# Expert outputs of a mixture-of-experts layer: stored one row per choice, or added by the scatter into one row per token

## The chip, the cores and the metric

The kernel runs on one core of a Trainium2 chip. The metric is the device time of one execution in microseconds, the median of several runs. A core has five engines with instruction queues of their own: TensorE (PE; its weight loads are shown as PEld), VectorE (DVE), ScalarE (ACT), GpSimd (POOL) and SyncE (SP). Sixteen DMA engines move data between HBM and the on-chip memory SBUF. Plain transfers are issued here from SP (queue q1) and ACT (q10), indirect ones, with a row index per partition, from POOL (q0).

## The reference

One encoder layer over 2048 tokens of 1024 channels in float32. After the attention half comes a mixture of experts: each token picks 2 of 32 experts, each expert being a SwiGLU of width 512, and the two results are weighted, summed, scaled per channel and added to the residual. A final RMSNorm ends it.

```
y_rows = lax.map(expert_block, (x_rows, blk_e)).reshape(rows, d)
picked = y_rows[dest].reshape(n, TOP_K, d)
out = jnp.einsum('nk,nkd->nd', topw.astype(h.dtype), picked)
...
x = x + gt2[:, None] * hier_moe(h, ...)
return rms_norm(x, g_final)
```

## The kernel before, in words

Four parts follow one another: modulation rows, first norm, projections and attention (to about 1215 us of the profile); gates and merge (to 1785 us); output projection, residual, second norm and router (to 2030 us); then the routing tables, the experts and a last stage. Every float32 matmul is made of three products of rounded parts ("hi" and "lo"), so ACT makes the hi part of each operand and DVE or POOL the lo part.

**Start of the attention part.** POOL clears a few tiles with memsets (lines 763 to 772), signals `attn_consts` and then makes the first lo tile (line 749), for which PE waits. SP's function `step` issues, for each of 128 tile steps, the attention outputs and the load of a 96 KB weight piece two pieces ahead.

**Routing tables.** DVE sorts the 4096 (token, choice) pairs into blocks of 128 rows, one expert per block; the last operations (lines 1524 to 1531) write `scatter_idx`, the flat pair number of each row, and `gather_idx`, the token number (the pair number shifted right by one). Unused rows point at padding. `pair_w[128, 16, 2]` holds the weights of the two choices of each token. The signal `tables_ready` lets POOL gather the first block.

**Experts.** There are 49 blocks here (49 scatters in the profile). For block g, POOL gathers 128 token rows (`gather_block`, line 832) by an indirect DMA into one buffer `xg`, PE transposes it (line 1866), does gate and up (line 1876, 48 matmuls), transposes the hidden rows, and does down (line 1887, 24 matmuls). In PE's order, `turn_rows(g+1)`, `down(g-1)`, `turn_hidden(g)` and `gate_up(g+1)` make one turn of the loop. ACT copies the result from PSUM to `y_sb` (`rows_out`, line 1107), and POOL writes its rows by an indirect DMA to `y_d[4096 + pad, 1024]`, one row per (token, choice) (`scatter_block`, line 839). Then POOL waits for that write (`y_out`), frees `y_sb` (`y_free`) and goes on. Each expert's weights, 12 pieces of 512 KB, come through a ring of six buffers on SP's queue; ACT (lines 1078, 1092) and DVE (lines 1538, 1547) split them, and a buffer is loaded again as soon as DVE is done with it. The gate and up weights have two halves in `gu`, for the expert at work and the next one. Two or more blocks of one expert in a row need no new weights.

**Last stage.** SP waits for the last lo part of the last expert, loads two broadcast rows `gt2b`, `gfb` and the residual of the first four token tiles (`xl`), waits for `experts_done`, and loads for each of 16 tiles both rows of each token (`yp`, 1 MB). Per tile ACT weighs the first row (`weigh`, line 1151), DVE adds the weighted second (1595), multiplies by `gt2b` (1596), adds `xl` (1597), ACT squares and sums (1169); after four tiles DVE and ACT make the reciprocal root (1601, 1155, 1605) and DVE scales the tile (`finish`, line 1609); SP stores it. Buffers go round in fours (`ROUND`), results in eights.

```
def scatter_block(g):
    nc.gpsimd.tensor_copy(si[:], scatter_idx[:, ds(g, 1)]).then_inc(sem("si_ready"), 1)
    pool.wait_ge(sem("si_ready"), g + 1)
    pool.wait_ge(sem("y_ready"), g + 2)
    pool.sem_inc(sem("row_dmas"), 1)
    nc.gpsimd.indirect_dma_start(y_d, ..., y_sb[:], None).then_inc(sem("y_out"), 16)
```

Of the kernel before, what the change touches and what calls it, by code (L numbers as in the profile page):

```python
# [9 lines left out]
I32 = mybir.dt.int32  # L10
ALU = mybir.AluOpType
# [5 lines left out]
P = 128  # L17
# [27 lines left out]
LAG = ROUND + 1  # L45
# [61 lines left out]
def body(nc, A, out, ctx):  # L107
# [9 lines left out]
    h2_d = dram("h2_d", [SEQ + PAD_ROWS // 2, D])  # L117
    y_d = dram("y_d", [2 * SEQ + PAD_ROWS, D])
# [60 lines left out]
    rden = m2("rden", [P, 2])  # L179
    assert m2.at <= top_start, (m2.at, top_start)  # L180
# [48 lines left out]
    gather_idx = tables("gather_idx", [P, MAX_BLOCKS + 2], I32)  # L229
# [66 lines left out]
    idx_f = m6("idx_f", [P, MAX_BLOCKS])  # L296

# [18 lines left out]
    assert m8.at <= nc.sbuf_usable_end, (m8.at, nc.sbuf_usable_end)  # L316
    m9 = Plan(tables.at)
    yp = [m9(f"yp{r}", [P, 2, D]) for r in range(ROUND)]
    acc = m9("acc", [P, 2 * ROUND, D])
    sq3 = m9("sq3", [P, D])  # L320
    ssq3 = m9("ssq3", [P, ROUND])
    ms3 = m9("ms3", [P, ROUND])
    rms3 = m9("rms3", [P, ROUND])
    rstd3 = m9("rstd3", [P, ROUND])

    assert m9.at <= ring_at
# [3 lines left out]
    xl = [early(f"xl{r}", [P, D]) for r in range(ROUND)]  # L330
# [117 lines left out]
    def _(sp):  # L448
# [145 lines left out]
        for k in range(KD):  # L594
# [6 lines left out]
            if k == 3:  # L601
# [4 lines left out]
                sp.dma_start(h2_d[SEQ:SEQ + PAD_ROWS // 2, :], zero_rows[:]).then_inc(sem("pads_out"), 16)  # L606
# [18 lines left out]
        sp.wait_ge(sem("pads_out"), 16)  # L625
# [49 lines left out]
        yv = y_d[0:2 * SEQ, :].rearrange("(t p two) n -> p t two n", p=P, two=2)  # L675
# [3 lines left out]
        def x1_in(t, r):  # L679
            sp.dma_start(xl[r][:], x1v[:, ds(t, 1)].rearrange("p a n -> p (a n)")).then_inc(sem(f"slot_in{r}"), 16)  # L680

        def outputs_in(t, r):
            sp.dma_start(yp[r][:], yv[:, ds(t, 1)].rearrange("p a two n -> p (a two) n")).then_inc(sem(f"slot_in{r}"), 16)

        def last_out(t, r):
            sp.wait_ge(sem("out_ready"), t + 1)
            sp.dma_start(ov[:, ds(t, 1), :].rearrange("p a n -> p (a n)"), acc_row(t)).then_inc(sem(f"out_stored{r}"), 16)

        for r in range(ROUND):
            sp.sem_inc(sem(f"out_stored{r}"), 16)  # L690
            x1_in(r, r)
        sp.wait_ge(sem("experts_done"), 1)
        for r in range(ROUND):
            outputs_in(r, r)

        def last_round(q, more):
            for r in range(ROUND):
                t = ROUND * q + r
                if more:
                    sp.wait_ge(sem("acc_ready"), t + 1)  # L700
                    outputs_in(t + ROUND, r)
                    x1_in(t + ROUND, r)
                if not isinstance(t, int) or t >= LAG:
                    last_out(t - LAG, (r - LAG) % ROUND)

        last_round(0, True)
        last_round(1, True)
        with sp.Fori(2, TT // ROUND - 1) as q:
            last_round(q, True)
        last_round(TT // ROUND - 1, False)  # L710
        for t in range(TT - LAG, TT):
            last_out(t, t % ROUND)
        for r in range(ROUND):
            sp.wait_ge(sem(f"out_stored{r}"), 16 * (TT // ROUND + 1))
# [1244 lines left out]
```

## Time and profile before

| what | value |
|---|---|
| time, median of 3 runs (lowest to highest) | 3124.01 us (3118.61 to 3124.83) |
| span of the profiled execution, first to last instruction | 3118.3 us |
| busy: PE, PEld, DVE, ACT, POOL | 89%, 75%, 53%, 48%, 27% |
| moved by DMA | 464.97 MB, mean 149 GB/s |
| first gather of the experts, last scatter issued | 2079.8 us, 3019.9 us |
| first load of the last stage, end of the span | 3023.4 us, 3118.3 us |

The span lies 0.3 us under the lowest of the three times; no other time of that execution is listed. Times in the views are in us from the start of the span, durations in us unless marked ns. A row of the timeline has start, duration, engine, line, operation, output and inputs, count and, in brackets, the idle time before and what ended it. "SPq" and "ACTq" are instructions that issue DMAs; their duration is that of the issue. In the table of stretches the figures behind each stretch are its length, the busy time of PE, PEld, DVE, ACT and POOL (with counts), the granted share of TensorE's clock, the share of time that the 16 DMA engines were busy, and GB/s.

### The profile page before, as it was taken

The numbers are of one execution on the slowest core, as the hardware profiler recorded it, in microseconds if no ns is written. First come the engines' busy times: TensorE is split into PE (matmuls) and PEld (weight loads), VectorE is DVE, ScalarE is ACT, GpSimd is POOL, SyncE is SP. The second block draws the span as 40 slices with busy tenths as digits, with TensorE's granted clock in tenths as the row PEclk, the third lists the DMA queues.
The fourth block names the chain that finished last, engine by engine and source line by source line (L and its number), as shares of the span: only waits on it lengthen the run. The fifth ranks groups of instructions, "written<-read, shape, count | busy, mean of one in ns | idle before, by whom it ended". The sixth has DMA issues, their size and how long they took to land.

```text
span 3118.3 us, 50716 instructions
## 1 busy us (share of the span) xinstructions
PE 2776.9 (89%) x14227; PEld 2329.9 (75%) x14229; DVE 1649.0 (53%) x3053; ACT 1484.1 (48%) x2593; POOL 826.3 (27%) x619
## 2 busy tenths in 40 slices
PE   8899999999999994799999889939999999999950
PEld 2399999999888873688787678827777787878740
DVE  3555655556677775312211143466856735375858
ACT  2455666767444442332322232226755634365744
POOL 1244444554322110244444311101111111111110
PEclk9999999999999995899999999959999999999985
DMA  7500000000000004543333354347977846376978
GB/s 267 191 23 26 26 23 23 26 24 25 21 19 14 10 11 159 174 139 102 120 119 120 115 190 161 125 167 281 374 265 271 311 152 222 141 294 235 383 291 323
DMA packets 205441, 464.97 MB, mean 149 GB/s; under 512 B 40054, under 2 KB 97398, under 8 KB 203340
## 3 DMA queue, kind: packets, MB, share of 16 engines
q1 hardware_dynamic: 186380, 403.49, 36.6%
q0 software_dynamic: 14400, 52.44, 4.4%
q10 hardware_dynamic: 4608, 8.39, 0.7%
q8 instruction: 28, 0.46, 0.1%
q14 instruction: 25, 0.20, 0.0%
HBM read 387.75 MB, written 76.50 MB: 149 GB/s over the span
## 4 chain that ended last, share of the span: by engine, by line
PE 71%; DVE 9%; issue 7%; DMA 6%; ACT 4%; DVEq 1%; ACTq 1%; SPq 1%; POOL 0%; POOLq 0%
PE bank L1682 14%; PE bank L1876 12%; PE bank L1791 6%; PE S_ps L1791 4%; PE bank L1804 4%; DMA sb_w_in<-in_w_gate_up 4%; PE E_ps L1791 3%; PE O_ps L1747 3%; PE S_ps L1887 3%; PE S_ps L1730 3%; PE E_ps L1887 3%; PE S_ps L1728 3%; PE bank L1648 2%; PE E_ps L1714 2%; PE S_ps L1804 1%
## 5 line engine op out<-in xcount | busy, mean ns | idle before, releaser
L1876 PE MATMUL bank<-sb_gu,sb_x_hiT 128*128 (+1 forms) x1568 | 496.9, 398 | 19.4 <-DVE sb_x_loT L1552 18.8
L749 POOL TENSOR_TENSOR sb_h_lo<-sb_hT,sb_h_hi 128x1024 fp32r<-128x1024 f32 x128 | 336.9, 2632 | 611.7 <-ACT sb_h_hi L865 611.7
L1682 PE MATMUL bank<-sb_w_hi,sb_h_hi 128*128 (+1 forms) x1024 | 401.8, 392 | 16.3 <-issue 9.0
L1876 PEld LDWEIGHTS bank<-sb_gu,sb_x_hiT 128*128 128x128 f32 x1568 | 295.3, 190 | 85.4 <-issue 21.6
L1682 PE MATMUL bank<-sb_w_hi,sb_h_lo 128*128 (+1 forms) x1024 | 344.6, 337 | 0.0
L1682 PE MATMUL bank<-sb_w_lo,sb_h_hi 128*128 (+1 forms) x1024 | 343.8, 336 | 0.0
L1538 DVE TENSOR_TENSOR sb_gu<-sb_w_in,sb_gu 128x1024 f32 (+1 forms) x256 | 303.6, 1223 | 56.5 <-ACT sb_gu L1078 51.6
L788 POOL TENSOR_TENSOR sb_g_lo<-sb_g_raw,sb_g_hi 128x1408 fp32r<-128x1408 f32 x66 | 217.7, 3321 | 409.3 <-ACT sb_g_hi L970 409.3
L1078 ACT ACTIVATE sb_gu<-sb_w_in 128x1024 f32 (+1 forms) x256 | 262.7, 1057 | 126.6 <-DMA sb_w_in<-in_w_gate_up 111.6
L1876 PE MATMUL bank<-sb_gu,sb_x_loT 128*128 (+1 forms) x784 | 309.8, 395 | 0.0
L1682 PEld LDWEIGHTS bank<-sb_w_hi,sb_h_hi 128*128 128x128 f32 x1024 | 193.9, 189 | 32.0 <-issue 20.4
L936 ACT ACTIVATE sb_eT<-E_ps 128x512 f32<-128x512 f32 (+1 forms) x160 | 108.5, 678 | 209.1 <-PE E_ps L1714 209.1
L945 ACT ACTIVATE sb_e_sb<-sb_e_sb,sb_o_row 128x256 f32<-128x256 f32 (+1 forms) x320 | 173.5, 545 | 62.9 <-DVE sb_snk L1315 59.3
L1682 PEld LDWEIGHTS bank<-sb_w_lo,sb_h_hi 128*128 128x128 f32 x1024 | 194.4, 190 | 10.4
L865 ACT ACTIVATE sb_h_hi<-sb_hT 128x1024 fp32r (+1 forms) x128 | 195.7, 1529 | 12.6 <-DVE sb_hT L1213 11.5
L1682 PEld LDWEIGHTS bank<-sb_w_hi,sb_h_lo 128*128 128x128 f32 x1024 | 193.0, 188 | 0.0
L1876 PEld LDWEIGHTS bank<-sb_gu,sb_x_loT 128*128 128x128 f32 x784 | 149.0, 190 | 33.5
L829 POOL COPY sb_gi<-sb_gather_idx 128x1 int32 (+1 forms) x51 | 17.3, 340 | 564.7 <-PE S_ps L1866 520.8
L1547 DVE TENSOR_TENSOR sb_dn_lo<-sb_w_in,sb_dn_hi 128x1024 fp32r<-128x1024 f32 x128 | 148.2, 1221 | 7.9 <-ACT sb_dn_hi L1092 7.9
L1299 DVE TENSOR_TENSOR sb_e_sb<-S_ps,sb_mask_dil 128x512 f32<-128x512 f32 x96 | 66.4, 692 | 153.3 <-PE S_ps L1728 153.3
L913 ACT ACTIVATE sb_qk_raw<-bank 128x256 f32<-128x256 f32 (+1 forms) x128 | 51.0, 398 | 173.1 <-PE bank L1682 173.1
L1304 DVE TENSOR_REDUCE sb_mx<-sb_e_sb 128x2 f32<-128x512 f32 (+1 forms) x160 | 126.6, 791 | 7.7
(337 smaller groups left out, 6033.2 us busy)
## 6 DMA issues: line engine op xcount, KB each, us to landing
sb_w_in<-in_w_gate_up SPq DMA_DIRECT2D x256, 512.0 KB, 5.4
sb_w_in<-in_w_expert_down SPq DMA_DIRECT2D x128, 512.0 KB, 5.6
sb_g_raw<-in_w_gb SPq DMA_DIRECT2D x66, 704.0 KB, 4.1
sb_wada<-in_w_ada SPq DMA_DIRECT2D x24, 1024.0 KB, 7.6
sb_yp<-y_d SPq DMA_DIRECT2D x16, 1024.0 KB, 6.8
sb_w_raw<-in_w_qkv SPq DMA_DIRECT2D x128, 96.0 KB, 1.9
sb_x_round<-in_x SPq DMA_DIRECT2D x4, 2048.0 KB, 12.6
mT_d<-sb_mg ACTq DMA_DIRECT2D x32, 256.0 KB, 2.0
```

Source lines behind the costliest of these rows:

```text
L749: nc.gpsimd.tensor_tensor(h_lo[c][:], tile_src(g, T), h_hi[c][:].bitcast(F32), ALU.subtract).then_inc(sem("h_lo_ready"), 1)
L788: nc.gpsimd.tensor_tensor(g_lo[c][:, cols], g_raw[j][:], g_hi[c][:, cols].bitcast(F32), ALU.subtract).then_inc(sem("g_lo_ready"), 1)
L865: nc.scalar.activation(h_hi[c][:], hT[:, :, ds(tok, P, step=dilation(g))], ACT.Copy).then_inc(sem("h_hi_ready"), 1)
L945: last = nc.scalar.activation(e_sb[u][:, h, 0:w], e_sb[u][:, h, 0:w], ACT.Exp, bias=row[:, h, HD:HD + 1], scale=SCALE, accum_out=row[:, h, ...
L1078: nc.scalar.activation(gu[:, ds(gu_row(e, 0, k), 1), :], w_in[slot][:].rearrange("p (a n) -> p a n", a=1), ACT.Copy).then_inc(sem("gu_hi_r ...
L1538: nc.vector.tensor_tensor(gu[:, ds(gu_row(e, 1, k), 1), :], raw, gu[:, ds(gu_row(e, 0, k), 1), :].bitcast(F32), ALU.subtract).then_inc(sem ...
L1547: nc.vector.tensor_tensor(dn_lo[:, k, :], w_in[(KD + k) % RING][:], dn_hi[:, k, :].bitcast(F32), ALU.subtract).then_inc(sem("dn_lo_ready"), 1)
L1682: last = nc.tensor.matmul(bank[c][:, 0:PASS_COLS].rearrange("p (a m) -> p a m", a=1), x[c][:, k, :], w[:, ds(row + k, 1), :], start=(k == ...
L1791: last = nc.tensor.matmul(PS[4 * c + dst][:].rearrange("p (a n) -> p a n", a=1), w[:, col:col + P], x, start=first and a == 0, stop=last_k ...
L1804: last = nc.tensor.matmul(PS[2 * c + j][:], x[c][:, k, :], w[:, k, j * 512:(j + 1) * 512], start=(k == 0 and a == 0), stop=(k == KD - 1 an ...
L1876: last = nc.tensor.matmul(PS[j][:].rearrange("p (a n) -> p a n", a=1), x[:, k, :], gu[:, ds(gu_row(e, part, k), 1), j * DE:(j + 1) * DE], ...
L1887: last = nc.tensor.matmul(PS[4 + j][:], x[:, k, :], w[:, k, j * 512:(j + 1) * 512], start=(k == 0 and a == 0), stop=(k == KE - 1 and a == 2))
```

## The change

- `y_d` goes; in its place stands an accumulator `acc_d[2048 + 128, 1024]` in HBM, one row per token, and `w_d[4096 + 128, 1]` with the weights. SP clears the accumulator from a zeroed tile `zero_t` (a new POOL memset of 128x1024 before `attn_consts`): 16 stores of 512 KB in the first four steps of each of the four attention groups, and at the first of them also 512 KB and 512 B of padding.
- One more DVE operation in the routing tables makes `row_idx`, the token number or a padding row of its own, used for gather and scatter both; the padding rows of `h2_d` double.
- Before the first block ACT stores `pair_w` into `w_d` (elements of 8 bytes).
- In the expert loop POOL fetches the 128 weights of the next block by one more indirect DMA (`weights_in`); ACT scales by them in `rows_out`, which now waits for them; the scatter adds to the accumulator in place of storing (`compute_op=ALU.add`).
- Last stage: SP loads the whole residual (`xl`, 8 MB in four loads) when `half_free` says that the unused half of `gu` is free, then, after `experts_done`, the accumulator (8 loads of 1 MB, into the other half). POOL multiplies each tile by `gt2b`, DVE adds `xl`, ACT squares, and the root and scaling go by pairs of tiles. Loops are written out; nothing is reused.

```
+            sp.dma_start(acc_d[n * P:(n + 1) * P, :], zero_t[:]).then_inc(sem("zeroed"), 16)
...
-        for q in qst:
+        for q in (*qst, zero_t):
             ch(nc.gpsimd.memset(q[:], 0.0))
...
+        link(nc.vector.scalar_tensor_tensor(row_idx[:], scatter_idx[:], -float(SEQ), token_i[:], ALU.add, ALU.max))
...
-            nc.gpsimd.indirect_dma_start(y_d, bass.IndirectOffsetOnAxis(ap=si[:, 0:1], axis=0), y_sb[:], None).then_inc(sem("y_out"), 16)
+            nc.gpsimd.indirect_dma_start(acc_d, bass.IndirectOffsetOnAxis(ap=si, axis=0), y_sb[:], None, compute_op=ALU.add).then_inc(sem("y_out"), 16)
+
+        def weights_in(g):
+
+            nc.gpsimd.tensor_copy(wi, scatter_idx[:, ds(g, 1)]).then_inc(sem("wi_ready"), 1)
+            pool.wait_ge(sem("wi_ready"), g + 1)
+            pool.sem_inc(sem("row_dmas"), 1)
+            nc.gpsimd.indirect_dma_start(w_row[:], None, w_d, bass.IndirectOffsetOnAxis(ap=wi, axis=0)).then_inc(sem("w_in"), 16)
...
+        pool.wait_ge(sem("zeroed"), 16 * ZEROED)
+        pool.wait_ge(sem("w_out"), 16)
+        weights_in(0)
         with pool.Fori(1, total) as g:
             pool.wait_ge(sem("xgT_done"), g + 2)
             gather_block(g + 2)
             scatter_block(g - 1)
+            weights_in(g)
             pool.wait_ge(sem("y_out"), 16 * g)
             pool.sem_inc(sem("y_free"), 1)
...
+        pool.wait_ge(sem("rows_in"), 112)
+        for t in range(TT):
+            pool.wait_ge(sem(ACC_IN[t // 2][0]), ACC_IN[t // 2][1])
+            nc.gpsimd.tensor_tensor(acc[:, t, :], acc[:, t, :], gt2b[:], ALU.mult).then_inc(sem("gated_rows"), 1)
...
+            act.wait_ge(sem("w_in"), 16 * (g + 1))
             for j in range(2):
-                last = nc.scalar.activation(y_sb[:, j * 512:(j + 1) * 512], PS[4 + j][:], ACT.Copy)
+                last = nc.scalar.activation(y_sb[:, j * 512:(j + 1) * 512], PS[4 + j][:], ACT.Copy, scale=w_row[:, 0:1])
...
+        act.dma_start(w_d[0:2 * SEQ, :].rearrange("(t p two) a -> p t (two a)", p=P, two=2), pair_w[:], allow_slow_non_contiguous=True).then_inc(sem("w_out"), 16)
...
                     down_high(g, e, 16)
+                    act.sem_inc(sem("half_free"), 1)
...
         sp.wait_ge(sem("dn_lo_ready"), KE * E)
...
+        sp.wait_ge(sem("half_free"), 1)
+        for r in range(4):
+            sp.dma_start(xl[:, 4 * r:4 * r + 4, :], x1v[:, 4 * r:4 * r + 4]).then_inc(sem(f"slot_in{r}"), 16)
+        sp.wait_ge(sem("experts_done"), 1)
+        for r in range(PAIRS):
+            sp.dma_start(acc[:, 2 * r:2 * r + 2, :], accv[:, 2 * r:2 * r + 2]).then_inc(sem(ACC_IN[r][0]), 16)
+        for t in range(TT):
             sp.wait_ge(sem("out_ready"), t + 1)
+            sp.dma_start(ov[:, t, :], acc[:, t, :]).then_inc(sem("out_stored"), 16)
...
+            nc.vector.tensor_tensor(acc[:, t, :], acc[:, t, :], xl[:, t, :], ALU.add).then_inc(sem("acc_ready"), 1)
...
+            for t in (2 * r, 2 * r + 1):
+                nc.vector.scalar_tensor_tensor(acc[:, t, :], acc[:, t, :], rstd3[:, t:t + 1], gfb[:], ALU.mult, ALU.mult).then_inc(sem("out_ready"), 1)
```

## Rows read from the trace of the kernel before

**Rows 1.** The page: DMA in 40 equal slices of the span.
```profile
DMA  7500000000000004543333354347977846376978
```
**Rows 2.** Waits in total, 2060 to 3020 us: us, times, longest.
```profile
ACT sb_gu L1078 <- DMA sb_w_in<-in_w_gate_up: 111.6, 141, 28.5
```
**Rows 3.** Table of stretches: two with a new expert each block, one without, last stage.
```profile
2183.00:2261.00 78.00, 74.11 (x336) 60.21 (x336) 66.62 (x65) 60.32 (x72) 13.68 (x16) 0.98 0.98 374
...
2578.00:2610.00 32.00, 32.00 (x152) 26.47 (x151) 14.40 (x16) 12.65 (x17) 5.01 (x8) 1.00 0.41 143
2884.00:2962.00 78.00, 73.79 (x340) 59.68 (x340) 67.91 (x65) 61.54 (x74) 14.98 (x17) 1.00 1.00 383
...
3028.00:3092.00 64.00, 0.00 (x0) 0.00 (x0) 57.96 (x52) 33.80 (x44) 0.00 (x0) 0.50 1.00 388
```
**Rows 4.** Timeline, end of the experts and start of the last stage.
```profile
3010.22 0.33 SPq L674 DMA_DIRECT2D sb_gt2b<-mod_rows  x1
...
3019.86 0.99 POOL L839 DMA_INDIRECT y_d<-sb_y_sb,sb_si  x1 [10.76 <-ACT sb_y_sb L1107]
3023.35 1.97 SPq L683 DMA_DIRECT2D sb_yp<-y_d  x4
...
3029.49 1.28 DVE L1595 SCALAR_TENSOR_TENSOR sb_acc<-sb_yp,sb_pair_w,sb_acc 128x1024 f32<-128x1024 f32 x1 [19.30 <-ACT sb_acc L1151]
```
**Rows 5.** Groups by line and form, 3004 us to the end: busy us, mean ns, idle.
```profile
L1609 DVE SCALAR_TENSOR_TENSOR sb_acc<-sb_acc,sb_rstd,sb_gfb 128x1024 f32 x8 | 10.2, 1280 | 0.4 <-DVE sb_rstd L1605 0.4
...
L1597 DVE TENSOR_TENSOR sb_acc<-sb_acc,sb_xl 128x1024 f32 x8 | 9.8, 1225 | 0.3
...
L1151 ACT ACTIVATE sb_acc<-sb_yp,sb_pair_w 128x1024 f32 x8 | 9.2, 1146 | 10.2 <-DMA out<-sb_acc 8.0 <-issue 2.1
...
L1092 ACT ACTIVATE sb_dn_hi<-sb_w_in 128x1024 fp32r<-128x1024 f32 x4 | 3.9, 1066 | 0.0
```
**Rows 6.** Timeline, the last scalings of the last stage.
```profile
3109.98 4.87 DVE L1609 SCALAR_TENSOR_TENSOR sb_acc<-sb_acc,sb_rstd,sb_gfb 128x1024 f32<-128x1024 f32 x4
```
**Rows 7.** One line's instructions, L797: duration ns min/median/max, first and last start.
```profile
L797 POOL TENSOR_TENSOR sb_m_lo<-sb_m_in,sb_m_hi x16: 2343/2400/2410, 1792.8 to 1998.8; 128x1024 fp32r<-128x1024 f32 x16
```
**Rows 8.** Timeline of the merge: POOL and DVE operations that overlap.
```profile
1213.71 3.29 POOL L788 TENSOR_TENSOR sb_g_lo<-sb_g_raw,sb_g_hi 128x1408 fp32r<-128x1408 f32 x1 [64.00 <-ACT sb_g_hi L970]
1214.03 3.52 DVE L1378 TENSOR_TENSOR sb_wsum<-sb_wsum 128x512 f32<-128x512 f32 x1
...
1217.69 0.69 DVE L1380 TENSOR_TENSOR sb_oa<-sb_wsum 128x512 f32<-128x512 f32 x1
```
**Rows 9.** One line's instructions, L1299 (an input in PSUM).
```profile
L1299 DVE TENSOR_TENSOR sb_e_sb<-S_ps,sb_mask_dil x96: 691/692/694, 158.7 to 802.0; 128x512 f32<-128x512 f32 x96
```
**Rows 10.** Timeline of POOL in one turn of the expert loop.
```profile
2578.28 0.99 POOL L839 DMA_INDIRECT y_d<-sb_y_sb,sb_si  x1 [5.12 <-ACT sb_y_sb L1107]
2588.80 0.18 POOL L829 COPY sb_gi<-sb_gather_idx 128x1 int32 x1 [9.53 <-PE S_ps L1866]
```
**Rows 11.** DMA issues: queue, operation, count, median us to landing.
```profile
sb_xg<-h_d,sb_gi POOLq DMA_INDIRECT x51, 7.6
y_d<-sb_y_sb,sb_si POOLq DMA_INDIRECT x49, 3.4
```
**Rows 12.** Timeline, start of the attention part.
```profile
137.34 0.99 POOL L764 MEMSET sb_qst<- 128x512 f32 x2 [10.83 <-DVE sb_hT L1213]
...
141.89 0.66 PE L1682 MATMUL bank<-sb_w_hi,sb_h_hi 128*128 128x384 f32 x1 [9.05 <-issue]
```
**Rows 13.** Timeline, end of the routing tables and first block.
```profile
2075.95 0.28 DVE L1526 SCALAR_TENSOR_TENSOR sb_idx_f<-sb_tab,sb_pad_id 128x64 f32<-128x64 f32 x1
...
2089.04 0.60 ACT L1100 ACTIVATE sb_x_hiT<-bank 128x512 fp32r<-128x512 f32 x1 [2.47 <-PE S_ps L1866]
```
**Rows 14.** Timeline of SP's queue, first loads: elements of 4 bytes.
```profile
0.83 0.46 SPq L473 DMA_DIRECT2D sb_c_col<-in_c  x1
...
3.86 5.65 SPq L484 DMA_DIRECT2D sb_pos_i<-in_positions  x1
```

More of the change, by code:

```diff
@@ L179, in body @@
     rden = m2("rden", [P, 2])
+    zero_t = m2("zero_t", [P, D])
     assert m2.at <= top_start, (m2.at, top_start)
@@ L316, in body @@
     assert m8.at <= nc.sbuf_usable_end, (m8.at, nc.sbuf_usable_end)
+    assert (E - 1 + 1) % 2 == 0 and 2 * KD == TT and 2 * DE == D
+    acc = Plan(gu_at)("acc", [P, TT, D])
+    xl = Plan(gu_at + TT * D * 4)("xl", [P, TT, D])
     m9 = Plan(tables.at)
-    yp = [m9(f"yp{r}", [P, 2, D]) for r in range(ROUND)]
-    acc = m9("acc", [P, 2 * ROUND, D])
     sq3 = m9("sq3", [P, D])
[L321 to L326, printed above, removed]
+    ssq3 = m9("ssq3", [P, TT])
+    ms3 = m9("ms3", [P, TT])
+    rms3 = m9("rms3", [P, TT])
+    rstd3 = m9("rstd3", [P, TT])
+    assert m9.at <= gu_at
     early = Plan(ring_at)
@@ L500, in _, with zero_rows_out @@
             piece(n, n % 2)
+        def zero_rows_out(T):
+            n = 4 * (T // TILES_PER_GROUP) + T % TILES_PER_GROUP
+            sp.wait_ge(sem("attn_consts"), 1)
+            sp.dma_start(acc_d[n * P:(n + 1) * P, :], zero_t[:]).then_inc(sem("zeroed"), 16)
+            if n == 0:
+                sp.dma_start(acc_d[SEQ:SEQ + P, :], zero_t[:]).then_inc(sem("zeroed"), 16)
+                sp.dma_start(w_d[2 * SEQ:2 * SEQ + P, :].rearrange("(a n) b -> a (n b)", a=1), zero_t[0:1, 0:P]).then_inc(sem("zeroed"), 16)
         def step(T, c, gs, loads):
             g = gs[4]
+            if isinstance(T, int) and T < STEPS and T % TILES_PER_GROUP < 4:
+                zero_rows_out(T)
             if g is not None:
@@ L685, in last_out @@
-        def last_out(t, r):
-            sp.wait_ge(sem("out_ready"), t + 1)
[L687 to L704, printed above, removed]
@@ L1625, in _, with total_row @@
-        last_round(0)
-        last_round(1)
-        with dve.Fori(2, TT // ROUND) as q:
-            last_round(q)
-        finish(TT - LAG, ROUND - 1)
-        means(TT // ROUND - 1)
-        inverse_roots(TT // ROUND - 1)
-        for r in range(ROUND):
-            finish(TT - ROUND + r, r)
+        def total_row(t):
+            dve.wait_ge(sem("gated_rows"), t + 1)
+            dve.wait_ge(sem(f"slot_in{t // 4}"), 16 * (MOD_LOADS + OUT_LOADS + 1))
+            nc.vector.tensor_tensor(acc[:, t, :], acc[:, t, :], xl[:, t, :], ALU.add).then_inc(sem("acc_ready"), 1)
@@ L1636, in _ @@
+        for t in range(TT):
+            total_row(t)
+            if t >= 2 and t % 2 == 0:
+                means(t // 2 - 1)
+            elif t >= 3:
+                finish(t // 2 - 1)
+        means(PAIRS - 1)
+        finish(PAIRS - 1)
     @block.tensor
```

135 lines of the change are left out of this document (42 added, 93 removed).

## Prediction

> **What bounds the kernel now.** I went from the page to the stages the change touches. The page's DMA slices [rows 1] say where the DMA engines are near full: not in the attention part (under a tenth), but in slices 29 and 38 of 40, in the experts (9), and in the last (8). The waits of the experts [rows 2] name what is late there: for 141 of the 256 gate and up pieces ACT stood waiting for the weight's DMA. The table of stretches [rows 3] separates two kinds of experts' time. Where every block has a new expert (2183 to 2261, 2884 to 2962) the DMA engines are busy 0.98 to 1.00 of the time at 374 and 383 GB/s and PE has gaps (74 of 78 us); where one expert has several blocks (2578 to 2610) DMA is at 0.41 and PE is full. A block is 84 matmuls and transposes (48, 24, 8 and 4), so the 336 of the first stretch are 4 blocks of 19.5 us, and the 152 of the other kind come at 17.7 us a block. The first kind is bound by bytes, the second by PE.
>
> The last stage [rows 4]: the first tile pairs are loaded at 3023.4, DVE starts at 3029.5, the span ends at 3118.3. The fourth stretch of [rows 3] shows DVE busy 58 of 64 us and the DMA engines at 1.00: both bound it. A tile costs DVE four operations of 1.22 to 1.28 us, two of which are in [rows 5], and the same sizes for lines 1595 and 1596: 5.0 us, 80 us for 16. The last scaling ends at 3109.98 + 4.87 = 3114.85 [rows 6]; its store takes until 3118.3, 3.45 us.
>
> **Last stage, step by step.** Removed: the load of a second row per token (8 MB), ACT's weighing, two of DVE's four operations. Added: POOL's multiplication by `gt2b`. DVE keeps 16 additions of 1.22 and 16 scalings of 1.28 us, 40 us. POOL's operation has the size and the two SBUF inputs of line 797: 2.40 us with hardly a spread [rows 7], 38.4 us for 16. Were they side by side, the stage would be half as long. But [rows 8] shows the two engines at once: POOL holds 1213.71 to 1217.00; DVE's line 1378 (128x512, all operands in SBUF) begins inside, takes 3.52 us and ends 0.55 us after POOL, where line 1380 of the same size takes 0.69 alone. DVE did nothing until POOL was done. An operation that reads its first input from PSUM [rows 9] takes 691 to 694 ns in all 96 cases, in the stage where POOL's tiles run beside it. Both DVE operations of the new last stage have two SBUF inputs, and POOL's too. So I take POOL and DVE one after the other. 16 x 2.40 = 38.4; 15 DVE operations behind a POOL one, each 0.14 us shorter as in the row, 1.07 us = 16.1; the other 17 alone at 1.24 = 21.1; means and reciprocals about 2: 77.6 us. The Trainium skill, "SBUF — State Buffer", section "Who interferes with whom", says that a DVE instruction with two SBUF inputs contends with a GpSimd one that reads SBUF, and that the second to issue is blocked until the first is done; by its whole operations, without the overlap of 0.14 us, the sum would be 79.7 us. The row's 77.6 is used.
>
> When does it start? The residual is not loaded early: its loads stand in SP's queue behind the wait for the last lo part, so they go out where the first load of [rows 4] does, at 3010.2; `half_free` is set by then (ACT's last split precedes DVE's). Before, 3.1 MB went out there; now 9.4 MB (two broadcast rows, 8 MB). The last scatter, at 3019.9, shares the engines with them, and the accumulator's loads queue behind them on q1. At the 388 GB/s of the last stage [rows 3], 9.4 MB, the scatter's 0.5 and what it reads (0.5) take 27 us, from 3011.5 (about 1.3 us for the first bytes) to 3038.5, and the first accumulator load 2.7 more: POOL starts at 3041.2, in place of DVE at 3029.5. End: 3041.2 + 77.6 + 3.45 = 3122.3, against 3118.3: **+4 us**. The 16 MB less of loads buy nothing, since what replaces DVE's two operations is one on POOL that DVE must wait for. Bounds: side by side, POOL's 38.4 and DVE's 40 plus 3 start together but for one POOL operation: 3041.2 + 2.4 + 43 + 3.45 = 3090, -28 us; with start 3 us sooner or later and the sum at 79.7, +1 to +9.
>
> **Expert loop.** The scatter no longer stores 512 KB, it adds: the engines must also read 512 KB of the accumulator. Before shows no such transfer. Below: the read is hidden beside the write, 0; no gain, since no byte leaves the loop. Above: each of the 49 blocks pays one more 512 KB at 400 GB/s (the gathers' own size), 1.3 us: +64. Only where DMA is last does it count, and [rows 2] counts those: 141 waited pieces are 17.6 loads of eight; 17.6 x 1.3 = **+23 us**, which I take, as a read of a gather's size is the nearest row. The Trainium skill, "Collectives: The Full Stack", section "The bandwidth ceiling: the fold count and why AG ≠ RS ≠ AR", says that an add in the DMA datapath needs two source reads on one read ring and ran at half a copy's rate; my estimate by it is the same 1.3 us, and no run here shows it yet.
>
> POOL's turn: between the scatter's issue (2578.28) and the next gather's index copy it idles 9.53 us [rows 10], while the write lands in 3.4 us and the gather itself in 7.6 [rows 11], needed a turn (17.7 us) later. `weights_in` (an index copy of 0.3 us, a wait of 0.8, an issue of 1.0) goes there, between scatter and `y_out`: hidden, about 7 us remain for a slower add, then some 7 more of the gather's lead; uncovered, each us costs 49. The weights are due a block later, when `rows_out` runs; behind ACT's new wait for them stand the hidden rows' eviction and the next split, for which PE waits, so late weights would cost in full, but a turn is five times the store's 3.4 us: hidden. ACT's scaling makes 1146 ns of 1066 (lines 1151 and 1092 in [rows 5]), 0.16 us a block beside the DMA wait: 0, at most 8.
>
> **Start and tables.** Memsets for attention start at 137.34 and PE's first matmul at 141.89 after 9.05 us idle [rows 12]; two of 128x512 take 0.99, so `zero_t` 1.0 us on that path: **+1.0**. The 18 clearing stores on SP's queue wait for `attn_consts` alone, and the next weight piece could not go earlier (it waits for a POOL operation behind it); 1.3 us each beside DMA under a tenth busy [rows 1], pieces loaded two ahead: 0; uncovered, 17 x 1.3 = 22. The new DVE operation has line 1526's size, 0.28 us, on the path to the first gather [rows 13]: **+0.3**. ACT's store of weights falls where ACT idles 2.47 us [rows 13]; a load of 4-byte elements took 0.46 us to issue, one that found others in the queue 5.65 [rows 14]: 0, at most 3. POOL's waits for it and for `zeroed` come after the third gather, with the loop's gathers queued behind them, some 20 us later. The doubled padding store precedes `h2_stored`, before the router and tables: 0.
>
> **Sum**: 4 + 23 + 1.3 = +28.3 on a span of 3118.3, which is 5.7 under the median of 3124.0; the steps are differences, so I add them to the median: **3152 us**.
>
> **Rivals.**
> 1. POOL and DVE do run side by side (they exclude each other only in the merge's layouts), and the add's read is hidden: -28 + 1.3 gives 3097. For: half the DVE work, 8 MB fewer loads. Against: [rows 8]. It decides as soon as overlapping DVE additions take under 1.5 us. Chance 0.12.
> 2. As forecast, but the read is hidden: +5.3, 3129. For: DMA at 0.98 may be waiting rather than moving. Chance 0.21.
> 3. Side by side, and the read costs: -28 + 23 + 1.3 = 3120. Chance 0.08.
> 4. The add is slow, not just double: past some 18 us to landing (3.4 + 7 + 7), POOL's wait for `y_out` holds every turn; 20 us would give 49 x 2 = +98 and 5: 3227. Against: the engines work on 128 rows at once. Chance 0.08.
>
> **The numbers.** Forecast (one after the other, the read costing 8 to 64 us): chance 0.51, its own range 3134 to 3190. The range leaves out rivals 1 and 4: **3112 to 3190**. A run of this kernel tells 0.2%, 6.2 us, from no change. Faster: rival 1 and a third of rival 3, 0.15. Same: the rest of 3 and two thirds of 2, 0.19. Slower: forecast, rival 4, a third of 2: 0.66.
>
> **What would show it.** In the last stage POOL's operations should start near 3041 plus the loop's delay, DVE's additions take about 3.4 us while POOL works and 1.22 after its sixteenth, and the stage be no shorter than 95 us from `experts_done`. In the experts, turns with a new expert should go from 19.5 to about 20.8 us and those without stay at 17.7, with ACT's wait for weight pieces well over 111.6 us. I am wrong if additions stay at 1.22 us beside POOL, or if such turns do not lengthen, or if turns without a new expert do.

## The result, and the profile after

The changed kernel took 3155.97 us (median of 4 runs, 3151.23 to 3164.0); the kernel before 3121.31 beside it. The ratio is 1.0124, 95% interval 1.0095 to 1.0153: slower by 1.2%. The forecast was 3152, slower. The profiled execution is the longest of the four (3164.0; span 3162.2 us, before 3118.3), so its loop is a little longer than usual; a second execution of the same kernel stands beside it below.

The page's DMA row, which answers to [rows 1]: 40 equal slices of the span, mean busy share of the DMA engines in tenths.

```profile
DMA  7510100100100006433333444368977846596985
```

The experts (from slice 28 on) are as full as before; the last slice has fallen from 8 to 5. So the last stage is no longer bound by bytes, and yet it became no shorter, as the table of stretches shows. Columns: from and to, length, busy us of PE, PEld, DVE, ACT, POOL (with instructions), clock, DMA share, GB/s. It answers to [rows 3], in the same order.

```profile
2186.00:2270.00 84.00, 78.00 (x336) 62.91 (x336) 67.04 (x65) 60.95 (x72) 22.39 (x24) 0.92 0.98 347
2585.00:2617.00 32.00, 32.00 (x154) 26.52 (x153) 5.34 (x8) 7.84 (x14) 6.97 (x11) 1.00 0.23 51
2922.00:3000.00 78.00, 73.15 (x320) 59.32 (x320) 61.45 (x59) 55.89 (x65) 21.47 (x23) 0.94 0.98 346
3085.00:3161.00 76.00, 0.00 (x0) 0.00 (x0) 70.90 (x48) 20.86 (x41) 50.61 (x16) 0.50 0.49 197
```

In stretches where every block has a new expert, the engines are as busy (0.98) but move 347 and 346 GB/s in place of 374 and 383, and TensorE's granted clock is 0.92 and 0.94 in place of 0.98 and 1.00; where no expert is loaded, PE is full as before. In the last stage DVE is busy 70.9 of 76 us and POOL 50.6, and the DMA engines half the time.

The waits of the experts in the changed kernel (us in total, times, longest), beside [rows 2]; and its DMA issues (median us to landing), beside [rows 11]:

```profile
ACT sb_gu L1088 <- DMA sb_w_in<-in_w_gate_up: 138.4, 142, 29.1
```

```profile
sb_xg<-h_d,sb_picks POOLq DMA_INDIRECT x51, 7.0
sb_w_row<-w_d,sb_picks POOLq DMA_INDIRECT x49, 5.8
acc_d<-sb_y_sb,sb_picks POOLq DMA_INDIRECT x49, 6.4
```

ACT waits as often for a weight piece, and 27 us longer in all. The adding scatter lands in 6.4 us, the storing one landed in 3.4.

Where did the time go? Take the loop from the first SiLU to the last of the 49 (min/median/max ns, first and last start). First the changed kernel, then the kernel before:

```profile
L1124 ACT ACTIVATE sb_hg<-bank x49: 573/579/598, 2108.5 to 3039.5; 128x512 f32<-128x512 f32 x49
```

```profile
L1113 ACT ACTIVATE sb_hg<-bank x49: 577/582/599, 2105.0 to 2996.6; 128x512 f32<-128x512 f32 x49
```

931.0 us against 891.6: +39.4 of the 43.9 us that the span grew. The rest lies ahead of the loop (+3.5) and between its last SiLU and the last eviction (+0.9); the last stage is unchanged. What lies ahead is mostly not the change's: the last router logits start 2.7 us later, and over all profiled executions of this study, whose code up to there differs by one memset and some stores at most, they start (DVE's addition of the router's bias) between 2028 and 2039 us.

The 48 turns (one SiLU's start to the next) are of two kinds: in 30, ACT splits the eight pieces of a next expert; in 18 it doesn't. I add up the turns of either kind from the start times in each trace. Before: 592.0 and 299.6 us. Changed: 624.0 and 307.0 in this execution, 621.1 and 299.6 in the second one. So **the loss lies in the 30 turns that load an expert: 29 us in the second execution, 1.0 each** (19.73 to 20.70); the others cost there what they did.

TensorE's clock is part of the picture. The whole loop in the table of stretches, the kernel before and the changed one:

```profile
2105.00:2996.60 891.60, 863.67 (x4010) 707.14 (x4009) 551.13 (x556) 511.83 (x650) 138.51 (x190) 0.99 0.72 269
```

```profile
2108.50:3039.50 931.00, 886.30 (x4011) 724.10 (x4009) 553.40 (x556) 519.81 (x651) 248.05 (x286) 0.96 0.77 259
```

For as many matmuls PE is busy 22.6 us longer. Its granted clock stands at the lower of two levels (0.50, that is 1.2 of 2.4 GHz) for 68.3 us of the loop, before for 10.2. Ahead of such a stretch PE has waited. One example: PE sits idle for 2.12 us until DVE has made the hidden rows, and from 2187.9 its clock is 0.50.

```profile
2187.03 0.66 PE L1863 MATMUL E_ps<-sb_ident,sb_hg 128*128 128x128 f32 x4 [2.12 <-DVE sb_hg L1553]
```

```profile
2187.90:2194.70 6.80, 6.09 (x14) 4.85 (x15) 5.60 (x6) 5.09 (x6) 3.44 (x3) 0.50 1.04 328
```

In the turns that load nothing this goes far to explain the 307.0 us: 27.3 us of them are at half clock, 13.7 in the second execution; the 29th turn alone takes 17.93 us, 6.8 of them at half clock, against 15.10 at full clock. In the load turns it is 41.0 us in both executions, against 3.4 before. Fifteen of the 30 load turns of the second execution have full clock throughout, and in the turn ahead of them too, in both kernels: these are 8.0 us longer in sum, 0.53 each. The other fifteen are 21.1 us longer. How much of that is the lower clock's own doing, and how much that of the late weights that also made PE wait, no run separates.

The last stage, from the timeline of the changed kernel (start, us, instruction, idle before it):

```profile
3062.19 0.68 ACT L1118 ACTIVATE sb_y_sb<-E_ps,sb_w_row 128x512 f32<-128x512 f32 x1
3063.68 1.61 POOL L833 DMA_INDIRECT acc_d<-sb_y_sb,sb_picks  x1 [8.88 <-ACT sb_y_sb L1118]
3073.58 13.30 SPq L704 DMA_DIRECT2D sb_acc<-acc_d  x8
3084.81 21.12 POOL L866 TENSOR_TENSOR sb_acc<-sb_acc,sb_gt2b 128x1024 f32<-128x1024 f32 x7 [19.52 <-DMA sb_acc<-acc_d]
3087.23 9.86 DVE L1582 TENSOR_TENSOR sb_acc<-sb_acc,sb_xl 128x1024 f32<-128x1024 f32 x3 [33.92 <-POOL sb_acc L866]
3097.01 2.30 DVE L1586 TENSOR_SCALAR sb_ms<-sb_ssq 128x2 f32<-128x2 f32 x1
...
3099.23 1.21 DVE L1582 TENSOR_TENSOR sb_acc<-sb_acc,sb_xl 128x1024 f32<-128x1024 f32 x1
...
3125.65 9.95 POOL L866 TENSOR_TENSOR sb_acc<-sb_acc,sb_gt2b 128x1024 f32<-128x1024 f32 x3
...
3133.33 3.35 DVE L1582 TENSOR_TENSOR sb_acc<-sb_acc,sb_xl 128x1024 f32<-128x1024 f32 x1
3136.68 1.22 DVE L1582 TENSOR_TENSOR sb_acc<-sb_acc,sb_xl 128x1024 f32<-128x1024 f32 x1
...
3156.61 2.48 DVE L1593 SCALAR_TENSOR_TENSOR sb_acc<-sb_acc,sb_rstd,sb_gfb 128x1024 f32<-128x1024 f32 x2
```

Three additions beside POOL take 9.86 us, 3.3 each; the last one that begins beside POOL 3.35; the first after POOL's sixteenth operation (3135.6) takes 1.22. Three additions take 1.21 us while POOL works (the first at 3099.23): each began some 0.02 us ahead of POOL's next operation, and that one took 3.39 us. So they shut each other out, as forecast, and the one that comes second waits.

### The profile page after: what moved, and what is told of

Its sections match the earlier page's. It is cut to its first block, busy times and chain, and to the rows that moved or that the text cites. A ratio compares the mean times of both kernels' runs of the same rounds, so it can differ in the third digit from the quotient of the medians.

```text
span 3162.2 us, 50841 instructions
## 1 busy us (share of the span) xinstructions
PE 2802.0 (89%) x14228; PEld 2349.0 (74%) x14229; DVE 1644.7 (52%) x3030; ACT 1470.9 (47%) x2578; POOL 989.9 (31%) x734
## 4 chain that ended last, share of the span: by engine, by line
PE 73%; DVE 10%; DMA 6%; issue 6%; ACT 3%; DVEq 1%; SPq 1%; ACTq 0%; POOL 0%; POOLq 0%
PE bank L1651 14%; PE bank L1845 14%; PE bank L1760 6%; PE bank L1773 4%; PE S_ps L1760 4%; PE O_ps L1716 3%; PE E_ps L1760 3%; PE S_ps L1856 3%; PE E_ps L1856 3%; PE S_ps L1699 3%; PE S_ps L1697 3%; DMA sb_w_in<-in_w_gate_up 3%; PE bank L1617 2%; PE E_ps L1683 2%; PE S_ps L1773 1%
## 5 line engine op out<-in xcount | busy, mean ns | idle before, releaser
L1845 PE MATMUL bank<-sb_gu,sb_x_hiT 128*128 (+1 forms) x1568 | 513.0, 410 | 15.1 <-DVE sb_x_loT L1548 15.1
L1845 PEld LDWEIGHTS bank<-sb_gu,sb_x_hiT 128*128 128x128 f32 x1568 | 305.7, 197 | 84.4 <-issue 17.0
L1534 DVE TENSOR_TENSOR sb_gu<-sb_w_in,sb_gu 128x1024 f32 (+1 forms) x256 | 306.0, 1224 | 85.8 <-ACT sb_gu L1088 79.7
L1845 PE MATMUL bank<-sb_gu,sb_x_loT 128*128 (+1 forms) x784 | 317.8, 405 | 0.0
L1651 PEld LDWEIGHTS bank<-sb_w_hi,sb_h_hi 128*128 128x128 f32 x1024 | 193.7, 189 | 30.7 <-issue 18.8
L833 POOL DMA_INDIRECT acc_d<-sb_y_sb,sb_picks x49 | 80.1, 1635 | 260.7 <-ACT sb_y_sb L1118 255.1
L823 POOL COPY sb_picks<-sb_row_idx 128x1 int32 (+1 forms) x51 | 18.2, 357 | 426.5 <-PE S_ps L1835 375.6
L923 ACT ACTIVATE sb_qk_raw<-bank 128x256 f32<-128x256 f32 (+1 forms) x128 | 50.8, 397 | 172.7 <-PE bank L1651 172.7
```

The costliest lines, as they stand in the source:

```text
L1534: nc.vector.tensor_tensor(gu[:, ds(gu_row(e, 1, k), 1), :], raw, gu[:, ds(gu_row(e, 0, k), 1), :].bitcast(F32), ALU.subtract).then_inc(sem ...
L1651: last = nc.tensor.matmul(bank[c][:, 0:PASS_COLS].rearrange("p (a m) -> p a m", a=1), x[c][:, k, :], w[:, ds(row + k, 1), :], start=(k == ...
L1845: last = nc.tensor.matmul(PS[j][:].rearrange("p (a n) -> p a n", a=1), x[:, k, :], gu[:, ds(gu_row(e, part, k), 1), j * DE:(j + 1) * DE], ...
```

## The experiments

Theory: the loop pays for the adding scatter's DMA time where DMA is last, and the last stage pays for POOL and DVE excluding each other. Rivals for the loop: the fetch of weights in POOL's turn, ACT's scaled eviction. Each ratio is to the kernel before on the same chip. "Load" and "other" are the sums of the 30 and the 18 turns, "half clock" is how long the granted clock stood at 0.50 in the load turns, "last" runs from the start of the last eviction to the end of the span; these four come from the one profiled execution of each kernel.

| kernel | median us | ratio, 95% interval | load | half clock | other | last |
|---|---|---|---|---|---|---|
| before | 3121.3 | | 592.0 | 3.4 | 299.6 | 99.8 |
| changed | 3156.0 | 1.0124 (1.0095 to 1.0153) | 624.0 | 41.0 | 307.0 | 100.1 |
| changed, again | 3150.7 | 1.0106 (1.0088 to 1.0124) | 621.1 | 41.0 | 299.6 | 100.8 |
| rows stored, not added | 3132.2 | 1.0039 (1.0025 to 1.0053) | 602.4 | 13.7 | 302.3 | 99.7 |
| weights fetched once | 3139.1 | 1.0060 (1.0039 to 1.0080) | 609.7 | 23.9 | 303.1 | 101.0 |
| both | 3126.2 | 1.0026 (1.0009 to 1.0043) | 598.4 | 10.2 | 302.3 | 99.2 |
| no weights at all | 3132.9 | 1.0038 (1.0024 to 1.0052) | 603.6 | 10.2 | 299.2 | 100.4 |
| padding rows not added | 3146.9 | 1.0092 (1.0071 to 1.0114) | 614.1 | 30.7 | 304.2 | 100.0 |
| weights by matmul | 3148.3 | 1.0086 (1.0064 to 1.0108) | 611.6 | 13.7 | 306.7 | 100.5 |
| early register loads | 3152.8 | 1.0111 (1.0095 to 1.0128) | 619.9 | 37.7 | 303.6 | 101.4 |
| gate's row on DVE | 3135.1 | 1.0052 (1.0032 to 1.0072) | 621.0 | 27.3 | 299.1 | 84.1 |
| three repairs | 3127.1 | 1.0025 (1.0012 to 1.0037) | 611.2 | 10.2 | 299.6 | 83.9 |
| four repairs | 3117.0 | 0.9993 (0.9984 to 1.0003) | 600.6 | 3.4 | 297.5 | 84.2 |
| and residual in halves | 3111.8 | 0.9969 (0.9958 to 0.9980) | 603.7 | 10.2 | 300.7 | 76.0 |

The load sum of an unchanged loop repeats within 3 us (621.0, 621.1, 624.0); the others wander by up to 8 us, in part with the clock, so a few us in the median are not read as an effect without the turns. The clock does not set the load sum by itself: the run with the gate's row on DVE has the same loop as the changed kernel and the same sum (621.0), with 27.3 us at half clock in place of 41.0. But from run to run both move together, so each price below holds what the clock adds.

**Changed, again.**

> The changed kernel as it is, once more, on the chip of the runs beside it, so that its parts can be set against it. All theories: 3148 to 3157 us. If the multiplication moved to DVE gave back 16.5 us, as its last stage says (100.6 to 84.1), the changed kernel stands at about 3152 beside a kernel before at 3119; then the plain scatter gave back about 20, the weights fetched once about 13, both about 26.

It stood at 3150.7.

**Rows stored, not added.**

```
-            nc.gpsimd.indirect_dma_start(acc_d, ..., y_sb[:], None, compute_op=ALU.add)
+            nc.gpsimd.indirect_dma_start(acc_d, ..., y_sb[:], None)
```

> The changed kernel with the scatter storing its rows instead of adding them; what is left out is the addition of a token's two rows. The expert stage (first gather to last eviction of rows) lasts 978.9 us in the changed kernel's profile and 938.2 in that of before. Theory (the added read of the accumulator occupies the DMA engines where expert weights are the last to arrive): the stage falls to 935 to 945, the time to about 3118, the landing of a scatter to about 3.4 us and the last wait for weights keeps its count. Rival A (the fetch of a weight per block, put into POOL's turn, is the cost): the stage stays over 970 and the time over 3148. Rival B (ACT's eviction with a scale, or its wait for the weight, is the cost): as rival A. The last stage stays at 100 to 101 us in all of them, because its loads and its arithmetic are the same.

The load turns fell by 19 of 29 us, landing went back to 3.4 us, the time to 3132, where 3118 was expected: most of the way, not all of it. The line of the scatter (ns min/median/max) in the changed kernel's second execution, and here:

```profile
L833 POOL DMA_INDIRECT acc_d<-sb_y_sb,sb_picks x49: 1607/1628/2020, 2128.4 to 3048.0; - x49
```

```profile
L833 POOL DMA_INDIRECT acc_d<-sb_y_sb,sb_picks x49: 989/989/1170, 2124.3 to 3029.5; - x49
```

What the addition does to the engines is in the stretches of the turn from the seventh SiLU. Changed kernel, second execution: the scatter in flight, then the weights' pieces alone. Below it the run with rows stored: scatter in flight, then pieces.

```profile
2227.00:2231.00 4.00, 4.00 (x13) 3.10 (x13) 3.89 (x4) 2.42 (x4) 1.72 (x2) 0.65 1.06 273
...
2234.50:2240.00 5.50, 5.50 (x30) 4.62 (x29) 4.90 (x4) 4.25 (x4) 0.46 (x1) 1.00 1.01 403
```

```profile
2222.00:2224.00 2.00, 2.00 (x10) 1.65 (x9) 2.00 (x3) 1.39 (x2) 1.18 (x1) 1.00 1.04 420
2224.00:2230.00 6.00, 6.00 (x28) 4.85 (x27) 4.70 (x4) 4.25 (x4) 0.00 (x0) 1.00 1.00 384
```

A busy share of 1.06 while the adding scatter runs goes with 273 GB/s, where the other three stretches have 384 to 420: the engines are occupied, and move less. In the traces' packets a row of 4096 bytes takes 327 ns at the median when added and 159 when stored; by the mean 403 and 160, since a tenth of the added rows take over 600.

**Weights fetched once; both; no weights at all.**

```
         with pool.Fori(1, total) as g:
             ...
             scatter_block(g - 1)
-            weights_in(g)
```

and `rows_out` waits for 16 only. "Both" adds the edit above. "No weights at all" adds `ACT.Copy` without `scale`, and no wait.

> The changed kernel with the weights of block 0 fetched once and used for every block; what is left out is the right weight of all other blocks, and one small gather with its index copy per block on POOL. Theory (the accumulator's read costs the 40 us of the expert stage): the stage stays at 970 to 979 us and the time at 3148 to 3156; at most some 0.2 us a block (128 packets of 4 bytes) comes back. Rival A (the weight fetch is the cost): the stage falls to about 940 and the time to about 3118. Rival B (ACT's scaled eviction): no change, 3156.

> Both edits: rows stored and not added, weights of block 0 fetched once; what is left out is the addition and the other blocks' weights. It tells whether the two costs add or share one place. Theory: as with the plain scatter alone within 6 us, stage 932 to 942, time 3112 to 3120. Rival A: stage about 938, and the plain scatter alone did nothing. Rival B (ACT): stage still over 970, since ACT's scaled eviction is all that is left of the change in the loop. If the time stays some 4 us above that of before with the stage at 938, these 4 us lie ahead of the first gather (the tables and the store of the weights).

> The changed kernel without weights: rows are evicted unscaled and one fetch of weights is left, which nobody waits for; what is left out is the weighting. Set against the run with the weights fetched once (load turns 610 us), only ACT's scale is taken away, 2 x 0.09 us per block. Theory (in load turns ACT's own work is on the path, so the dearer eviction costs 30 x 0.18 = 5 us): load turns about 604, time about 3134. Rival (ACT waits for weights in these turns, so its work is hidden): 610, and 3139.

The fetch is not free: 11.4 us of load turns come back with it (621.1 to 609.7), where the theory allowed little. With rows stored it is worth 4.0 (602.4 to 598.4). Both together stand at 3126, over the 3112 to 3120 expected: with neither addition nor fetch 6.4 us are left, for which the scale is the candidate: taking it away from the run with weights fetched once gives 6.1 (609.7 to 603.6), in time 3139 to 3133. The evictions of the run without weights (ns min/median/max) against those of the changed kernel:

```profile
L1116 ACT ACTIVATE sb_y_sb<-S_ps x49: 597/597/612, 2128.8 to 3030.8; 128x512 f32<-128x512 f32 x49
L1116 ACT ACTIVATE sb_y_sb<-E_ps x49: 592/594/629, 2129.3 to 3031.3; 128x512 f32<-128x512 f32 x49
```

```profile
L1118 ACT ACTIVATE sb_y_sb<-S_ps,sb_w_row x49: 687/687/701, 2131.6 to 3061.6; 128x512 f32<-128x512 f32 x49
L1118 ACT ACTIVATE sb_y_sb<-E_ps,sb_w_row x49: 679/679/711, 2132.2 to 3062.2; 128x512 f32<-128x512 f32 x49
```

0.09 us twice a block, 30 times, is 5 us: ACT's own work counts nearly in full in these turns. (The half clock falls from 23.9 to 10.2 us as well; but in the 17 load turns that have full clock in both runs, and in the turn ahead, 0.23 us each come back.) What is left when only the addition stands is 603.6 - 592.0 = **11.6 us for the addition alone**; taken out of the whole change it was worth 18.7.

**Padding rows not added.**

```
-            ..., y_sb[:], None, compute_op=ALU.add)
+            ..., y_sb[:], None, bounds_check=SEQ - 1, oob_is_err=False, compute_op=ALU.add)
```

> The changed kernel with indices of padding rows (token number past the sequence) dropped by the scatter, so that only rows of tokens are added; nothing of the result is left out. 49 blocks hold 49 x 128 = 6272 slots for 4096 rows, so 2176, or 35%, of the added rows go. Theory (the DMA engines' time for the added rows is the cost: a row's packet takes 327 ns where a stored row takes 159): the plain scatter took away 0.25 us x 6272 / 16 = 100 us of all engines' time and gave back about 20; this takes 2176 x 0.43 / 16 = 58 us away and gives back about 12, to 3140. Rival A (a cost per scatter, whatever its rows: its issue of 1.63 us on POOL, or ACT's register loads of 0.9 to 1.5 us while it runs): the time stays within 3 us of the changed kernel's.

The load turns fell by 7.0 us, not 12, and the time by 3.8, which is within what the other turns wander. In the load turns the indirect rows take 140 us of engine time (packets over 16 engines) in the changed kernel, 105 here and 81 where all rows are stored: 35 of 59 us went, so of the 18.7 us some 11 were due. 7.0 is short of that, and in proportion to the 11.6 us that the addition costs alone. The fall is over the 3 us by which the sum repeats, so the bytes seem to count; a part that each scatter costs whatever its rows (rival A) is not ruled out.

**Weights by matmul.** The one-hot rows, multiplied by the weights' two 16-bit halves, are placed by 32 more matmuls into `w_tab`; `w_d`, its store and `weights_in` go.

```
+            nc.vector.tensor_tensor(w_oh[k][:, :, i, :], blk_oh[k][:, :, 1, :], w_half[i]..., ALU.mult)
...
+                last = nc.tensor.matmul(PS[4]..., lane_oh[k][:, t, :], w_oh[k][:, t]...)
...
-  ..., ACT.Copy, scale=w_row[:, 0:1])
+  ..., ACT.Copy, scale=w_tab[:, ds(g, 1)])
```

> The changed kernel with the weights of all blocks placed once into a table in SBUF by 32 matmuls on the one-hot rows that place the token numbers (weights split into two halves of 16 bits), and no store of weights, no gather of weights; nothing is left out. Theory (each fetch of 128 weights holds up the DMA engines for most of a microsecond, in which they are 0.6 busy): as with the weights fetched once, 10 to 15 us less than the changed kernel, less 2 to 4 us for the placing at the start, so 3139 to 3145. Rival A (the gain of fetching once came from ACT no longer waiting for a weight of its own block): same as the theory here, since ACT waits for nothing either; told apart by the wait table, which shows no wait of ACT on the weight in the changed kernel. Rival B (the wrong weights of that run changed something else): no gain, 3150 or more.

The load turns are 9.5 us shorter, as with one fetch, but the time only 2.4: the shortest turn, which loads nothing, went from 15.10 to 15.31 us with the column's address worked out on ACT. 3139 to 3145 was expected. The load turns bear out that the fetch costs, with every weight right; the time alone does not.

**Early register loads.** ACT reads `expert_of` for three blocks after `rows_T` in place of two reads at a block's start.

```
+            if more:
+                e_was, e, e_next = expert(g - 1), expert(g), expert(g + 1)
```

> The changed kernel, whose ACT reads the experts' numbers for the next block into registers in the middle of a block, ahead of the eviction of rows, instead of at the block's start, where the adding scatter is in flight; nothing is left out. In the changed kernel these reads take 0.28 us at the median, but 0.9 to 1.5 us in many of the 30 turns that load an expert, 40.8 us in all against 28.6 before. Theory 1 (these reads hold up the first high halves of the next expert's weights, so that they are a good part of what the addition costs): the 30 load turns go from 621 us to about 611, the time from 3151 to about 3140. Theory 2 (the reads wait where ACT would wait for weights anyway; the addition costs by the DMA engines' time alone): load turns within 3 us of 621, the time within 3 us of 3151.

Theory 2. The reads went from at most 1.48 us to at most 0.30 and the load turns moved by 1.2 us. A slow instruction beside the scatter, and no cost that shows; that ACT would have waited for the piece anyway is the likely reason, not a measured one.

**Gate's row on DVE.**

```
-            nc.gpsimd.tensor_tensor(acc[:, t, :], acc[:, t, :], gt2b[:], ALU.mult)
+            nc.vector.tensor_tensor(acc[:, t, :], acc[:, t, :], gt2b[:], ALU.mult)
```

> The changed kernel with the multiplication of the last stage by the gate's row moved from POOL to DVE, one row ahead of the residual's addition; nothing is left out. Theory (POOL's multiplication and DVE's operations on two SBUF tiles shut each other out, so that 16 x 2.40 of POOL and 16 x 2.50 of DVE come one after the other): without POOL, DVE has 16 x (1.22 + 1.22 + 1.28) = 59.5 us instead of the pair's 77.6, the last stage falls from 100.6 to about 83 and the time to about 3138. Rival A (they run side by side and DVE's own work is the bound): DVE has 59.5 instead of 40, the stage grows by about 20, 3175. Rival B (the loads of residual and rows set the stage's pace): no change, 3156, stage 100 to 101.

The last stage fell to 84.1 us (expected 83), while DVE does 16 more operations. None takes longer than 1.23 us now (multiplication, then addition):

```profile
L1577 DVE TENSOR_TENSOR sb_acc<-sb_acc,sb_gt2b x16: 1215/1218/1226, 3067.8 to 3117.1; 128x1024 f32<-128x1024 f32 x16
...
L1584 DVE TENSOR_TENSOR sb_acc<-sb_acc,sb_xl x16: 1215/1218/1221, 3070.0 to 3119.5; 128x1024 f32<-128x1024 f32 x16
```

Giving work to the idle engine had cost 16 us. This settles what the last stage paid for.

**Repairs together.** Three: weights by matmul, gate's row on DVE, and the bound above for scatter and gather. Four: POOL copies a block's column of `w_tab` into `w_row`, and the early loads. Last, the residual in two halves:

```
-        for r in range(4):
+        for r in range(2):
             residual_in(r)
         sp.wait_ge(sem("experts_done"), 1)
         for r in range(PAIRS):
             ...
+            if r in (2, 4):
+                residual_in(r // 2 + 1)
```

> Three repairs together, nothing left out: weights by matmul, padding rows neither gathered nor added, and the gate's row multiplied on DVE. Theory: the sum of the three, 12 + 10 + 16 us, and some 3 to 6 us for the rows that are no longer gathered, so about 3110, under the kernel before (3119). Rival (the first two free the same DMA time where only one of them is needed): 16 + 12, about 3124, the same as before within 0.2%.

> Four repairs together, nothing left out: weights placed by matmul (a block's column copied by POOL), padding rows neither gathered nor added, the experts' numbers read in the middle of a block, the gate's row multiplied on DVE. The run with three of them stood at 3127 beside a kernel before at 3120, with 0.3 us more in each turn that loads nothing, from the column's address on ACT, which is gone here (some 5 us). Theory 1 of the early reads: load turns below 605, time about 3113, faster than before. Theory 2: load turns 611, time about 3121, the same as before.

> The four repairs, and the residual loaded in two halves: rows of tiles 0 to 7 ahead of the wait for the last scatter, the rest between the loads of the accumulator; nothing is left out. With all of the residual ahead, the first accumulator rows land 11.5 us after their load is issued and DVE's chain of 59 us starts there. Theory (8 MB of residual queued ahead hold the first accumulator load up; the forecast put the stage's start by this): 4 MB less ahead at 383 GB/s is up to 11 us, of which the load's own way leaves about 5; the last stage falls from 84.2 to about 79, the time to about 3112, 0.25% under the kernel before. Rival (the accumulator's load is slow by itself, as the scatter's rows have only just been added): the stage stays at 84, the time at 3117.

Three together gave 3127, near the rival's 3124: dropping padding rows took nothing more from the load turns (611.2, as with the matmul alone). Four gave 3117, the same as before by its interval: the load turns fell by another 10.6 us, once the column's address was off ACT. The early loads changed in the same step, but gave 1.2 alone; and the profiled execution with four repairs is the fastest of its eleven (3105.4), so its turns may be short for its median. With the residual in halves the last stage fell by 8 us, more than the 5 expected, and the time by 5. The timelines of the run with four repairs and of the last one:

```profile
3029.75 13.56 SPq L706 DMA_DIRECT2D sb_acc<-acc_d  x8
3041.21 1.22 DVE L1602 TENSOR_TENSOR sb_acc<-sb_acc,sb_gt2b 128x1024 f32<-128x1024 f32 x1 [31.03 <-DMA sb_acc<-acc_d]
```

```profile
3046.24 1.39 SPq L709 DMA_DIRECT2D sb_acc<-acc_d  x3
...
3051.28 1.22 DVE L1607 TENSOR_TENSOR sb_acc<-sb_acc,sb_gt2b 128x1024 f32<-128x1024 f32 x1 [23.05 <-DMA sb_acc<-acc_d]
```

The first accumulator rows arrive 5.0 us after their load is issued, where they took 11.5 behind all of the residual; 3111.8 us is **0.31% faster than the kernel before** (0.20 to 0.42).

## Why the forecast was right, and where it wasn't

The total and the sign were right (3152 forecast; 3156.0 and 3150.7 measured), the last stage for the reason given, the loop only in part.

- **POOL and DVE in turn: right.** The chain of 77.6 us took 74.3 (3084.81 to 3159.09). POOL's 16 took 50.8 us with the pauses, not 54.5: a DVE operation between two of POOL's held the next one up by (50.8 - 38.4) / 15 = 0.83 us on average, not 1.07 as [rows 8] gave. By the whole operations of the Trainium skill's "SBUF — State Buffer", "Who interferes with whom", it would have been 79.7; the rule decides who waits, and the trace agrees (3.3 us beside POOL, 1.22 after), but the overlap is larger. Rivals 1 and 3 fall with it.
- **The stage's start: right.** POOL began 22.6 us after the last eviction's start (3062.19 to 3084.81), DVE before 11.0 after ([rows 4], eviction at 3018.45): +11.6, forecast +11.7. That the residual ahead in the queue is the reason is shown by the run in halves. With the chain 3.3 us shorter, the stage's end came out at +0.3, not +4.
- **The loop: right in place and nearly in sum, wrong in parts.** The 30 turns with a new expert lengthened, and the others did not but for the clock, as forecast. But the step "17.6 x 1.3 = +23" for the addition is mis-sized: alone it costs 11.6 us, beside the fetch and the scale 18.7. The 1.3 us holds by the medians (168 ns more for each of 8 rows an engine is 1.34 us); by the means it is 1.9. The Trainium skill's "Collectives: The Full Stack", "The bandwidth ceiling: the fold count and why AG ≠ RS ≠ AR", has an add at half a copy's rate, for the ring of a collective; 327 against 159 ns agrees. What fails is that a wait counted in [rows 2] turns into time in full: over 30 turns it is 0.39 us each alone and 0.62 beside the others.
- **Two steps costed at nothing failed.** ACT's scaling ("0, at most 8") was covered by the DMA wait, I said: it costs 6, inside its bound. And `weights_in`, "hidden": it costs 4 us where rows are stored, 11 where they are added. Hidden was its place in POOL's turn, which indeed had room; nothing else was asked. Taken away one after the other, fetch, scale and addition give 11.4 + 6.1 + 11.6 = 29.1, all that was lost, as the steps of one chain of runs must; taken in the order addition, fetch, scale they are 18.7, 4.0 and 6.4. So the costs lean on each other, and the forecast's 23 for the loop was near 29 in part by luck: one term too large, two at nothing. That PE would run more of the loop at half clock was no term at all.
- **What the fetch does is open.** In the trace its 512 bytes are 16 packets of 32 bytes, 15 ns each at the median, no time worth naming; but in 17 of the 30 load turns (changed kernel, second execution) the engines' busy share is under 0.9 while they pass, where it is 1.03 around them. Counted over the stretches of all 30 that is 6.2 us lost, about half of the 11.4. Whether this is the cause, and where the other half lies, in the queue behind the scatter or in POOL's later turn, no run tells.
- **Tables +0.3: right** (from the addition of the router's bias to the first gather's index copy 42.66 us before, 42.92 after). **Start +1.0: not told apart.** `zero_t` took 0.95 us; PE's first matmul of the attention part starts at 141.89 before, and between 139.95 and 143.29 over the other executions. Rival 4 fell: landing 6.4 us. Rival 2 held in part: the read is not hidden, but a part of its price is.

## What to carry to other kernels

In a stage where the DMA engines are 0.98 busy, an engine that has to split a buffer before it is loaded again is on the path too: 0.18 us of ACT a block, "beside the DMA wait", cost 6 us in 30 turns. Work handed to an idle POOL was no gain here, where DVE's operations have two SBUF inputs: one engine doing all was 16 us faster than two taking turns. And a sum that comes out is no proof of its terms: the runs that took parts away found two terms put at nothing that cost 6 and 4 to 11 us, and one put at 23 that costs 12 to 19. What a part costs depends on which others stand, so it has to be taken out in more than one order. Where PE is made to wait, look at its granted clock before all is put on what it waited for.

## What the runs showed of the hardware

- A DVE operation on 128x2 elements, line 1586, took 2.30 us each of the three times beside POOL's multiplication, 0.16 to 0.17 otherwise. The Trainium skill's "SBUF — State Buffer", "Who interferes with whom", lists `tensor_scalar` among the operations that can take the shared ports; the trace agrees, however small the operation is.
- An activation with a scale from SBUF takes 0.09 us more than one without (687 against 597 ns). The Trainium skill's "ScalarE: Activation LUTs", "What ACT_TABLE_LOAD costs", puts 93 ns on each such operand; the rows agree.
- POOL's issue of a scatter took 1.63 us with an addition, 0.99 without.
- ACT's register loads, 0.28 us at the median, took up to 1.5 us while an adding scatter was in flight, and at most 0.87 with a storing one.
- A busy share of the DMA engines is no rate: 1.06 went with 273 GB/s during an addition and 1.01 with 403 without.
- A wait of PE can cost more than itself: after 2.12 us idle its granted clock was 0.50, and three matmuls of gate and up took 1.28 us (from 2189.62 in the changed kernel), where they take 0.69 at 1.00 (from 2217.43).
